# A decoder layer on eight cores: the column order of the far context products

**Profiler page.** The page is one execution under the profiler, slowest core; times in us unless marked ns, Lnnn a source line. Parts: engine busy times, 40 slices in busy tenths (PEclk is TensorE's granted clock), DMA queues, the critical chain, the costliest instruction groups (busy, mean ns, idle before and its releaser), DMA issues.

```text
span 264.2 us, 5183 instructions; the slowest of 8 cores (263.0 to 264.2 us)
## 1 busy us (share of the span) xinstructions
PE 257.2 (97%) x2073; PEld 236.1 (89%) x2073; DVE 163.5 (62%) x412; ACT 104.6 (40%) x220; POOL 6.6 (3%) x24
## 2 busy tenths in 40 slices
PE   8999999999999999999999999999999999999991
PEld 8888888789879999898999999999999999999981
DVE  2587981192798433346033299987777777777763
ACT  4758870400275522334143433442242242242262
POOL 2000000150000000000000000000000000000000
PEclk9999999999999999999999999999999999999999
DMA  7999995394999999995028995999999999542002
GB/s 190 258 310 311 321 335 202 83 264 148 259 274 343 331 316 311 339 338 213 4 82 228 305 343 124 194 319 323 327 336 324 342 305 332 187 143 97 1 2 79
DMA packets 17016, 63.03 MB, mean 239 GB/s; under 512 B 1888, under 2 KB 2400, under 8 KB 16352
## 3 DMA queue, kind: packets, MB, share of 16 engines
q1 hardware_dynamic: 16704, 62.24, 74.9%
q10 hardware_dynamic: 288, 0.46, 0.5%
HBM read 62.16 MB, written 0.52 MB: 237 GB/s over the span
## 4 chain that ended last, share of the span: by engine, by line
PE 95%; DVE 2%; ACT 1%; issue 1%; POOL 0%; ACTq 0%; POOLq 0%
PE score L994 29%; PE bank L994 16%; PE score L1097 4%; PE bank L1097 4%; PE bank L901 4%; PE bank L900 4%; PE bank L899 4%; PE bank L906 2%; PE score L935 2%; PE bank L940 2%; PE bank L936 2%; PE bank L935 2%; PE score L936 2%; PE score L940 2%; PE score L899 2%; PE score L901 2%
## 5 line engine op out<-in xcount | busy, mean ns | idle before, releaser
L994 PEld LDWEIGHTS score<-h_norm,w_late 128*128 128x128 f32 x272 | 31.9, 190 | 0.6
L994 PE MATMUL score<-h_norm,w_late 128*128 128x130 f32 x272 | 32.4, 274 | 0.0
L550 ACT ACTIVATE act_z<-z_g 128x128 f32<-128x128 f32 x22 | 6.9, 311 | 49.4 <-DVE z_g L736 49.4
L672 DVE TENSOR_TENSOR wd_lo<-wd_raw,wd_hi 128x1024 fp32r<-128x1024 f32 x21 | 25.6, 1219 | 0.0
L510 ACT ACTIVATE wd_hi<-wd_raw 128x1024 fp32r<-128x1024 f32 x22 | 23.0, 1045 | 0.0
L899 PE MATMUL bank<-wd_hi,a_hi 128*128 128x512 f32 x44 | 18.8, 427 | 0.0
L994 PE MATMUL bank<-h_norm,w_late 128*128 128x130 f32 x144 | 17.4, 274 | 0.0
L901 PE MATMUL bank<-wd_hi,a_lo 128*128 128x512 f32 x44 | 17.3, 394 | 0.0
L900 PE MATMUL bank<-wd_lo,a_hi 128*128 128x512 f32 x44 | 17.3, 393 | 0.0
L994 PEld LDWEIGHTS bank<-h_norm,w_late 128*128 128x128 f32 x144 | 17.0, 190 | 0.3
L1097 PE MATMUL score<-far_T,x_far 64*128 64x256 f32 (+1 forms) x96 | 15.4, 382 | 0.0
(11 more groups left out here) (254 smaller groups left out, 551.6 us busy)
## 6 DMA issues: line engine op xcount, KB each, us to landing
w_late<-in_wb SPq DMA_DIRECT2D x31, 512.0 KB, 16.9
wd_raw<-in_wd SPq DMA_DIRECT2D x22, 512.0 KB, 12.1
w_first<-in_wb SPq DMA_DIRECT2D x19, 512.0 KB, 15.9
w_late<-in_wa SPq DMA_DIRECT2D x8, 512.0 KB, 14.4
x_raw<-in_xt SPq DMA_DIRECT2D x7, 512.0 KB, 8.2
w_first<-in_wa SPq DMA_DIRECT2D x7, 512.0 KB, 12.7
x_far<-in_xk SPq DMA_DIRECT2D x2, 1536.0 KB, 19.7
wv_raw<-in_wv SPq DMA_DIRECT2D x2, 1024.0 KB, 11.2
```

Of the source, the lines that this page charges most:

```text
L672: dve.tensor_tensor(wd_lo[:, n], wd_raw[:, n], wd_hi[:, n].bitcast(F32), ALU.subtract).then_inc(wd_made, 1)
L994: ins = pe.matmul(p, tile[:, k, :], rhs(k), start=first and k == ks[0], stop=last and k == ks[-1])
```

**Starting point.**

| what | value |
|---|---|
| time, median of 3 runs | 266.05 us |
| time, lowest and highest | 265.91 and 309.24 us |
| time of the profiled execution | 265.94 us |
| its span, slowest core (8 cores: 263.0 to 264.2 us) | 264.2 us |
| TensorE busy, matmuls (PE) | 257.2 us, 97%, x2073 |
| TensorE busy, weight loads (PEld) | 236.1 us, 89%, x2073 |
| VectorE busy | 163.5 us, 62% |
| ScalarE busy | 104.6 us, 40% |
| granted TensorE clock, cores | 0.994 to 0.999 |
| share of the chain that ended last | PE 95%, DVE 2%, ACT 1%, issue 1% |
| read from HBM | 62.16 MB |

**Task.**

```python
DILATED_CONFIGS = ((128, 1), (512, 4), (2048, 16))

def dilated_branch(q, k, v, slopes, window, dilation):
    ...
    s = jnp.einsum('bhrnqd,bhrnkd->bhrnqk', qb, kk)
    ...
    p = jnp.exp(s - m[..., None])
    l = jnp.sum(p, axis=-1)
    o = jnp.einsum('bhrnqk,bhrnkd->bhrnqd', p, vv)

def hybrid_mixer(h, w_in, mix_conv_w, attn_out_g, conv_out_g, w_out):
    ...
    attn = dilated_attention(heads(q) * (HEAD_DIM ** -0.5), heads(k), heads(v))
    attn = group_rmsnorm(attn, attn_out_g, N_HEADS)
    y = gate_b * causal_dwconv(gate_c * u, mix_conv_w)
    y = group_rmsnorm(y, conv_out_g, N_CONV_GROUPS)
    return jnp.concatenate([attn, y], axis=-1) @ w_out
```

**Modification.** The moving operand, that is the far probabilities, and the PSUM output of each far context product are both given as a two-dimensional pattern: columns 0, w/2, 1, w/2 + 1, and so on, for a width w. Each value still lands where it landed before. The weights (`x_far`), the rounds, the waits and the copies are as they were.

```diff
+        def two_streams(t):
+
+            return t.rearrange("p (b a) -> p a b", b=2)
...
                                 tile = (GROUPS - 1) * pair + g % 2 + c
                                 width = LANES + (0 if g < 2 else 2 * HEADS if (g, c) == (3, 0) else HEADS)
-                                ins = pe.matmul(p[:, 0:width], x_far[rows, tile, k * P:(k + 1) * P], far_T[rows, c, g, 0:width],
+                                ins = pe.matmul(two_streams(p[:, 0:width]), x_far[rows, tile, k * P:(k + 1) * P], two_streams(far_T[rows, c, g, 0:width]),
                                                 start=r == 0, stop=r == 2)
```

**After the run.** Run time went up by 2.1%.

The changed kernel takes 271.62 us (271.54 to 271.79, 4 runs). Its ratio to the kernel before is 1.0213, with a 95% interval of 1.0188 to 1.0238: slower by about 2.1%, or 5.6 us. That it is slower is clear; whether by more than 2% the interval leaves open.

What follows compares the result with a forecast made beforehand. The prediction took TensorE to bound the kernel at the far context products. Scattered accesses hidden under the f32 rate and unchanged weight loads summed to 0 of 21.35 us, giving 266.3 us, with a range of 265.4 to 287.9 us.

Steps and rivals of the forecast that it cites:

- the other side: Far context products: a scattered access exceeds the slack, in the read or in PSUM; 42.7 us, kernel 287.4 us; chance 0.47.
- no change: Far context products: scattered accesses stay hidden, 0 of 21.35 us added, kernel 266.3 us; chance within 2% 0.52.
- what bounds the kernel there: Far context products, 102.42 to 123.77 us: TensorE is busy then and after, so changes reach the end almost whole.
- what the change leaves alone: Whole kernel: no instruction, byte or wait added or removed, weight loads the same; a gain over 2% got chance 0.01.
- the step that a scattered access hides under the f32 rate: Far context products: a scattered access costing up to two 0.45 ns slots hides under 0.84 ns per column, adding 0.
- the likeliest case: Far context products keep their 21.35 us, kernel 266.3 us; chance within 2% 0.52.
- the two cases: Far context products either unchanged, kernel 266.3 us, chance 0.52, or at half rate, kernel 287.4 us, chance 0.47.

**Why the prediction was wrong.**

The cause of the slower kernel is the scattered read of the moving operand from SBUF. With the read alone in two streams the far context products took 26.83 us, as in the change (26.82), and the kernel 271.47 us, as in the change (271.62). With the write to PSUM alone in two streams they took 21.35 us, as before, and the kernel 266.22 us. The prediction named this as the other side, at a chance of 0.47, and forecast no change at 0.52.

**Right: what bounds the kernel there.** The prediction said that TensorE is busy in the products and after them, so that their loss reaches the end almost whole. The products lost 5.47 us and the span 5.6 us. With read and write both at a stride of 32 bytes it holds at another size: 23.95 us lost in the products, 24.0 in the span.

**Right: what the change leaves alone.** Instructions, weight loads (187 ns before and after) and clock (1.00) stayed as they were, and no gain came.

**Wrong: the step that a scattered access hides under the f32 rate.** The prediction took 0.45 ns per column, the pace of the MLP's contiguous products in fp32r (the float32 mode of those products), as what a read needs, compared it with 0.84 ns per column of the f32 products here, and allowed a scattered access two such slots, 0.90 ns. It said itself that no row showed that allowance, and it was too small. Where every read was 32 bytes past the last, a column took 1.81 ns, four such slots, against 0.85. The contiguous rate says what a read costs when neighbours share their 16 bytes, and nothing of one that does not. With two streams the column took 1.07 ns, over the allowance as well and 0.22 ns more than in plain order: 25,024 steps x 0.22 ns = 5.5 us. With that step the likeliest case, no change at 266.3 us, fell.

**Wrong in size: the other side.** The prediction named the slower case at half the rate for every column, 42.7 us for the products and 287.4 us for the kernel. Two streams came to 1.26 times the time of the products, not twice. That price is near the one of a stride of 32 bytes, which measured 45.30 us and 289.98 us. The measured 271.62 us lies within the stated 265.4 to 287.9 us only because the range joined the two cases; neither of them gives it.

**Wrong in place: PSUM.** The prediction also held the writes of two tiles at once for a possible cost. Scattered writes cost nothing measurable, neither half a row apart (ratio 0.9999, interval 0.9982 to 1.0015) nor, added to the strided read, 32 bytes apart (289.98 against 289.99 us with the read alone; a cost smaller than that of the read might not show there).

Whether the read costs anything extra went, in these runs, by whether neighbours in the order lie in the same 16 bytes. The order 0, 2, 1, 3 within 16 bytes took 21.35 us; the order 0, 4, 1, 5, 2, 6, 3, 7, which goes to and fro between two neighbouring stretches of 16 bytes, took 26.86 us on cores at full clock, as much as streams about 512 bytes apart. By the Trainium skill, page "SBUF — State Buffer", section "Specifications (TRN2)", SBUF has lines of 16 bytes and each access that crosses to a new line pays a penalty. The runs agree on where a cost arises: none within 16 bytes (21.35 us), some where every read crosses (26.86 us in two streams, 45.30 us at a stride of 32 bytes). They do not show one penalty for each crossing, as these two cross equally often. The same page, in its section "Door 1: The DMA port swizzle", says that "any non-contiguous PSUM access pattern significantly slows down matmuls"; for these f32 products the measurement differs, 21.35 us with the write in two streams as with it plain, and the measurement decides.

Three things stay open. Why two streams pay only 0.22 ns per column and a stride of 32 bytes pays 0.96 was not tried: in two streams each 16 bytes are still used four times, by turns with another 16, and in the stride once and then again a run later, which would fit a small store that keeps the last few stretches, but no run shows one. Whether the limit is a boundary at every 16 bytes, or the length of a jump, was not separated: the free order jumps by 8 bytes at most, the costly one by 12 and 16. And whether each of the two tiles side by side pays for itself, or both share one limit, was not tried, as both were changed together in every run.

**What to carry to other kernels.**

Let the innermost order of a moving operand walk through SBUF in steps that stay within 16 bytes, or let the copy that fills the tile do the permuting, which was not tried here: on a path that TensorE bounds, an f32 product whose columns are read 32 bytes apart took 2.12 times as long, and one read as two streams 1.26 times. A PSUM output in two streams was free in these f32 products, so where a layout has to be turned, first try to turn it on the way out. Before assuming that a slower data type hides a worse access pattern, look for a row with such a pattern, or price both the partly and the fully scattered case and weigh them; a contiguous row does not bound it.

**What the runs showed of the hardware that was not expected.**

- The write to PSUM in two streams half a row apart, with two tiles of the array writing different banks at once, ran at the pace of the plain write: 0.43 us for four records of 256 columns.
- The distance between two streams in SBUF made no difference: 26.86 us at 16 bytes and 26.82 at about 512.
- A read in which every column lies in other 16 bytes than the one before has no single price: 0.85 ns per column in plain order, 1.07 in two streams, 1.81 at a stride of 32 bytes.
